# A kernel's first block: modulation's products moved into attention, gate tiles into the joined stage, GpSimd's products to VectorE

### Which function is being tuned?

```python
def token_shift_mix(z, mu):
    prev = jnp.pad(z, ((0, 0), (1, 0), (0, 0)))[:, :-1]
    return z + (prev - z) * mu

def rwkv7_branch(z, mu, w0, w_up, a0, a_up, k_k, k_a, r_k, ln_g, ln_b):
    z = token_shift_mix(z, mu)
    r, k, v, g, wd, ad = split_cols(z, RWKV_COLS)
    ...
    w = jnp.exp(-DECAY_SCALE * jax.nn.sigmoid((w0 + jnp.tanh(wd) @ w_up).astype(f32)))
    a = jax.nn.sigmoid((a0 + ad @ a_up).astype(f32))
    kk = k * per_head(k_k)
    kk = kk / jnp.maximum(jnp.linalg.norm(kk, axis=-1, keepdims=True), 1e-12)
    k = k * (1.0 + (a - 1.0) * per_head(k_a))
    ...                                        # the recurrence over the tokens
    bonus = jnp.sum(r * k * r_k.astype(f32), axis=-1, keepdims=True) * v
    return ((y + bonus) * jax.nn.silu(g.astype(f32))).astype(z.dtype)
# dilated_branch: softmax over the three groups' log-sum-exps weights their outputs, times silu(gate)
# after the branches: x = x + concat(y_a, y_b, y_c) @ w_out
```

### What does the change do?

- Attention's side tiles are now the two of v and the one of decay and rate, in two slots instead of four and one bank instead of two. The other two slots hold one unit of the modulation's weights (one slot instead of three); all twelve units are multiplied in attention, and VectorE takes their sums there.
- The three gate tiles are projected in the joined stage. ScalarE copies their sums; behind its exponentials it makes `(1 - mu) * z`, and VectorE adds `mu * prev`.
- GpSimd has no work in the joined stage. Its three products (k by its scale, the normalised k by the rate, that by the growth) stand in VectorE's order.
- The diagonals and the maximum of the joined stage lie in the raw buffer's first tiles, since h is still read; the output projection's weights have two slots instead of three.

```diff
@@ -345,7 +345,7 @@
 
-ADA_ROUNDS, ADA_STRIPS, ADA_SLOTS = 3, 4, 3
+ADA_ROUNDS, ADA_STRIPS, ADA_SLOTS = 3, 4, 1
 ADA_K = KT // DEPTH
@@ -362,8 +362,8 @@
 
-    def load(self, sp):
-        for i in range(ADA_ROUNDS * ADA_K):
+    def load(self, sp, first, last):
+        for i in range(first, last):
             if i >= ADA_SLOTS:
@@ -400,11 +400,11 @@
 
-    def load(self, sp):
-        for j, (weights, _) in enumerate(self.tiles):
+    def load(self, sp, first=0, last=None):
+        for j in range(first, len(self.tiles) if last is None else last):
             if j >= self.slots:
                 sp.wait_ge(self.s["side_done"], j - self.slots + 1)
-            sp.dma_start(self.ring[:, j % self.slots], weights).then_inc(self.s["side_landed"][j % self.slots], 16)
+            sp.dma_start(self.ring[:, j % self.slots], self.tiles[j][0]).then_inc(self.s["side_landed"][j % self.slots], 16)
@@ -609,12 +609,29 @@
         with phase(nc, scores_ready=0, bank_free=0, max_ready=0, exp_done=0, probs_ready=0, transposed=0,
-                   probs_t_ready=0, pv_done=0, out_done=0, dve=0, beside=0, between=0, **SideProjection.SEMAPHORES) as (block, s):
+                   probs_t_ready=0, pv_done=0, out_done=0, dve=0, beside=0, between=0, **SideProjection.SEMAPHORES,
+                   **(SideModulation.SEMAPHORES if ada else {})) as (block, s):
             side.attach(s)
+            if ada:
+                ada.attach(s)
+            units = lambda i: ADA_ROUNDS * ADA_K * min(i, n) // n
+            tiles = len(side.tiles)
+            if ada:
+                begin = lambda j: n * j // tiles
+                tile_of = lambda i: max(j for j in range(tiles) if begin(j) <= i)
+                within = lambda i, j: side.kt * (i - begin(j)) // (begin(j + 1) - begin(j))
+                side_share = lambda i: side.products if i >= n else side.kt * tile_of(i) + within(i, tile_of(i))
+            side_mid = lambda i: (side_share(i) + side_share(i + 1)) // 2
 
...
             def _(sp):
-                side.load(sp)
+                if ada:
+                    side.load(sp, 0, 2)
+                    ada.load(sp, 0, ADA_ROUNDS * ADA_K // 2)
+                    side.load(sp, 2)
+                    ada.load(sp, ADA_ROUNDS * ADA_K // 2, ADA_ROUNDS * ADA_K)
+                else:
+                    side.load(sp)
@@ -631,7 +648,10 @@
                         last.then_inc(s["scores_ready"], 1)
-                    side.multiply(pe, (side_share(i) + side_share(i + 1)) // 2)
+                    if not ada or side_share(i) % side.kt:
+                        side.multiply(pe, side_mid(i))
+                    if ada:
+                        ada.multiply(pe, units(i + 1))
                     if 2 <= i <= n + 1:
@@ -687,6 +707,8 @@
                 for i in range(n + 3):
+                    if ada and i and units(i) // ADA_K > units(i - 1) // ADA_K:
+                        ada.take(dve, units(i) // ADA_K - 1)
                     if i < n:
@@ -858,7 +880,10 @@
                                      out=by_residue(od[:, g, :], t), gate=None))
-        side = SideProjection(nc, M, [mixed(j) for j in range(early, N_R)], KT, h, ring, 4, (6, 7))
+        rest = [*range(early, R_G), R_WA]
+        side = SideProjection(nc, M, [mixed(j) for j in rest], KT, h, ring, 2, (6,))
+        slot = ring[:, 2:4].rearrange("p u k c -> p (u k c)").rearrange("p (g n) -> p g n", n=S)
+        ada = SideModulation(nc, M, w_ada, M.cols("c_part"), ada_rows, slot, 7)
@@ -996,13 +1022,13 @@
 
-def combine_and_prepare(nc, M, dg, od, maxima, sums, y, room, z, at, bt, kt_, bonus, end_decay, up, ada, side, sbt, col):
+def combine_and_prepare(nc, M, dg, od, maxima, sums, y, room, z, at, bt, kt_, bonus, end_decay, up, gates, side, raw, sbt, col):
 
...
     r, k, v = z[:, R_R:R_R + 3, :], z[:, R_K:R_K + 3, :], z[:, R_V:R_V + 3, :]
-    keep, lse = sbt("keep", [P, RP]), sbt("lse", [P, 24])
+    keep, lse, stay = sbt("keep", [P, RP]), sbt("lse", [P, 24]), sbt("stay", [P, RP])
     logw, cum, rate, tmp, grow = (sbt(x, [P, RP, S]) for x in ("logw", "cum", "rate", "tmp", "grow"))
@@ -1010,14 +1036,14 @@
                tanh_done=0, raised=0, sig_done=0, kk_made=0, squares=0, normed=0, root=0, inv_norm=0, kk_spread=0,
-               kk_ready=0, log_ready=0, exps=0, scale_ready=0, k_ready=0, rated=0, grown=0, rk_ready=0, rk_summed=0, dve=0,
-               **SideModulation.SEMAPHORES, **SideProjection.SEMAPHORES) as (block, s):
-        ada.attach(s)
+               kk_ready=0, log_ready=0, exps=0, scale_ready=0, rk_ready=0, rk_summed=0, stay_ready=0, gate_raw=0, gate_kept=0,
+               gate_landed=2, gate_done=0, dve=0, **SideProjection.SEMAPHORES) as (block, s):
+        gates.attach(dict(side_landed=s["gate_landed"], side_done=s["gate_done"], side_taken=s["gate_raw"]))
         side.attach(s)
...
         def _(sp):
-            ada.load(sp)
+            gates.load(sp)
             side.load(sp)
@@ -1029,6 +1055,7 @@
                                  stop=True).then_inc(s["raised"], 1)
+            gates.multiply(pe, KT)
             for g in range(3):
@@ -1041,15 +1068,15 @@
                                  stop=True).then_inc(s["normed"], 1)
-            ada.multiply(pe, ADA_K)
+            gates.multiply(pe, 2 * KT)
             pe.wait_ge(s["inv_norm"], 1)
...
                                  stop=True, tile_position=(32 * j, 0)).then_inc(s["kk_spread"], 1)
-            ada.multiply(pe, ADA_ROUNDS * ADA_K)
-            pe.wait_ge(s["ada_taken"], ADA_ROUNDS)
+            gates.multiply(pe, gates.products)
             pe.wait_ge(s["combined"], 3)
+            pe.wait_ge(s["gate_raw"], RP)
             side.multiply(pe, side.products // 2)
@@ -1068,6 +1095,8 @@
                 nc.scalar.activation(tmp[:, j, :], at[:, j, :], ACT.Square).then_inc(s["squares"], 1)
+            act.wait_ge(s["stay_ready"], 1)
+            gates.take(act, 1)
             act.wait_ge(s["group_spread"], 6)
@@ -1078,24 +1107,18 @@
             nc.scalar.activation(logw[:, :, :], logw[:, :, :], ACT.Exp, scale=-DECAY_SCALE).then_inc(s["exps"], 1)
-
-        @block.gpsimd
-        def _(pool):
-            pool.wait_ge(s["scale_ready"], RP)
-            nc.gpsimd.tensor_tensor(k, k, bt[:, :, :], ALU.mult).then_inc(s["k_ready"], 1)
-            pool.wait_ge(s["kk_ready"], RP)
-            pool.wait_ge(s["k_ready"], 1)
-            nc.gpsimd.tensor_tensor(bt[:, :, :], at[:, :, :], rate[:, :, :], ALU.mult).then_inc(s["rated"], 1)
-            pool.wait_ge(s["exps"], 2)
-            pool.wait_ge(s["rated"], 1)
-            nc.gpsimd.tensor_tensor(bt[:, :, :], bt[:, :, :], grow[:, :, :], ALU.mult).then_inc(s["grown"], 1)
-            pool.wait_ge(s["grown"], 1)
+            gates.take(act, RP)
+            for j in range(RP):
+                act.wait_ge(s["gate_raw"], j + 1)
+                nc.scalar.activation(z[:, R_G + j, :], raw[:, R_G + j, 1:S + 1], ACT.Identity,
+                                     scale=stay[:, j:j + 1]).then_inc(s["gate_kept"], 1)
 
...
             own.mark(V.tensor_scalar(keep[:, :], M.cols("k_a"), -1.0, 1.0, ALU.mult, ALU.add))
+            V.tensor_scalar(stay[:, :], M.cols("mu")[:, R_G:R_G + RP], -1.0, 1.0, ALU.mult, ALU.add).then_inc(s["stay_ready"], 1)
             for j in range(RP):
@@ -1113,6 +1136,8 @@
             V.tensor_tensor(logw[:, :, :], cum[:, :, :], logw[:, :, :], ALU.subtract).then_inc(s["log_ready"], 1)
+            dve.wait_ge(s["scale_ready"], RP)
+            own.mark(V.tensor_tensor(k, k, bt[:, :, :], ALU.mult))
             dve.wait_ge(s["first_ready"], 1)
@@ -1121,7 +1146,6 @@
             V.reciprocal(norms, norms).then_inc(s["inv_norm"], 1)
-            ada.take(dve, 0)
             dve.wait_ge(s["share_exp"], 1)
@@ -1131,27 +1155,31 @@
                 own.mark(V.tensor_tensor(share[:, g, :], share[:, g, :], total, ALU.mult))
-            ada.take(dve, 1)
             own.settle()
...
                 V.tensor_tensor(y[:, 5 + g, :], share[:, g, :], dg[:, g, :], ALU.mult).then_inc(s["combined"], 1)
-            ada.take(dve, 2)
-            dve.wait_ge(s["k_ready"], 1)
             for j in range(RP):
...
             dve.sem_inc(s["rk_ready"], 1)
+            dve.wait_ge(s["kk_ready"], RP)
+            own.mark(V.tensor_tensor(bt[:, :, :], at[:, :, :], rate[:, :, :], ALU.mult))
             dve.wait_ge(s["exps"], 3)
...
             own.mark(V.tensor_copy(end_decay[:, :, :], tmp[:, :, CH - 1:S:CH]))
-            dve.wait_ge(s["rated"], 1)
-            own.mark(V.scalar_tensor_tensor(out=at[:, :, :], in0=at[:, :, :], scalar=-1.0, in1=logw[:, :, :],
+            own.step(V.scalar_tensor_tensor(out=at[:, :, :], in0=at[:, :, :], scalar=-1.0, in1=logw[:, :, :],
                                             op0=ALU.mult, op1=ALU.mult))
+            own.mark(V.tensor_tensor(bt[:, :, :], bt[:, :, :], grow[:, :, :], ALU.mult))
+            for j in range(RP):
+                dve.wait_ge(s["gate_kept"], j + 1)
```

(47 more changed lines are left out.)

### What does the profiler show before the change?

One profiled execution on the slowest core, in us unless ns is written; L12 is line 12 of the kernel. 1 busy time (PEld: TensorE's weight loads), 2 busy tenths in 40 slices (PEclk: granted clock), 3 DMA queues, 4 the chain that ended last, 5 costly groups with the idle time before them and its releaser, 6 DMA issues. The chain is left out here.

```text
span 2718.5 us, 44595 instructions
## 1 busy us (share of the span) xinstructions
PE 2357.4 (87%) x18814; PEld 1273.8 (47%) x18814; DVE 1015.9 (37%) x1798; ACT 468.4 (17%) x855; POOL 243.9 (9%) x180
## 2 busy tenths in 40 slices
PE   7988969968989886987887987889979759999998
PEld 3643428623464342853443433588634444444443
DVE  1176675231037666523214541554320141111112
ACT  1021421011102241101212241221110101011000
POOL 0113110000020401000004620300000000000000
PEclk9989979989999997998898997999989869999999
DMA  4121050021302123002101101100031239999996
GB/s 149 51 70 62 9 205 3 22 78 43 108 21 88 51 75 131 18 7 93 47 31 62 39 24 51 44 4 19 18 124 62 79 158 393 422 422 422 422 422 280
DMA packets 59427, 328.12 MB, mean 121 GB/s; under 512 B 6768, under 2 KB 9328, under 8 KB 30064
## 3 DMA queue, kind: packets, MB, share of 16 engines
q1 hardware_dynamic: 59248, 325.56, 30.9%
HBM read 320.82 MB, written 4.72 MB: 120 GB/s over the span
## 5 line engine op out<-in xcount | busy, mean ns | idle before, releaser
L418 PE MATMUL ps<-store,side_ring 128*128 128x512 f32 x928 | 455.0, 624 | 20.9 <-DMA side_ring<-in_w_rwkv 6.6
L418 PEld LDWEIGHTS ps<-store,side_ring 128*128 128x128 f32 x928 | 167.2, 195 | 204.5 <-issue 180.2
L2175 PE MATMUL ps<-expert_ring,xe 128*64 128x512 f32 x1024 | 223.1, 593 | 1.5 <-DVE xe L2236 1.5
L333 PE MATMUL ps<-store,side_ring 128*128 128x512 f32 x384 | 168.4, 601 | 1.9 <-DVE store L299 1.9
L2175 PEld LDWEIGHTS ps<-expert_ring,xe 128*64 128x64 f32 x1024 | 73.8, 137 | 148.0 <-issue 148.0
L333 PEld LDWEIGHTS ps<-store,side_ring 128*128 128x128 f32 x384 | 74.1, 194 | 95.0 <-issue 92.2
L1446 PE MATMUL ps<-store,weight_ring 128*128 128x512 f32 x256 | 112.0, 593 | 1.9 <-DVE store L299 1.9
L2200 PE MATMUL ps<-expert_ring,store 128*64 128x512 f32 x512 | 111.6, 594 | 0.0
L1962 PE MATMUL ps<-store,weight_ring 128*128 128x512 f32 x224 | 99.2, 606 | 10.6 <-DMA weight_ring<-in_w_merge 10.6
L2228 DVE SCALAR_TENSOR_TENSOR x<-ps,mod,x 128x512 f32<-128x512 f32 x72 | 54.0, 751 | 124.3 <-PE ps L2163 118.8
L546 DVE COPY attn_tok<-ps 128x456 f32<-128x456 f32 (+1 forms) x12 | 6.2, 519 | 234.8 <-PE ps L536 234.8
(11 more groups left out here) (404 smaller groups left out, 3893.0 us busy)
## 6 DMA issues: line engine op xcount, KB each, us to landing
expert_ring<-in_w_expert SPq DMA_DIRECT2D x192, 1024.0 KB, 15.1
raw<-in_w_ada SPq DMA_DIRECT2D x24, 1024.0 KB, 6.2
side_ring<-in_w_attn SPq DMA_DIRECT2D x34, 512.0 KB, 3.9
side_ring<-in_w_rwkv SPq DMA_DIRECT2D x26, 512.0 KB, 3.6
weight_ring<-in_ple_gate SPq DMA_DIRECT2D x16, 512.0 KB, 3.9
side_ring<-in_w_conv SPq DMA_DIRECT2D x12, 512.0 KB, 3.6
store<-in_w_merge SPq DMA_DIRECT2D x10, 512.0 KB, 3.9
weight_ring<-in_w_merge SPq DMA_DIRECT2D x3, 1536.0 KB, 6.5
```

The costliest lines, as they stand in the source:

```text
L333: last = nc.tensor.matmul(ps[:, u, :], ring[:, u, k, :], src[:, k, :], start=(k == 0), stop=(k == kt - 1))
L418: ins = self.nc.tensor.matmul(self.ps[:, self.banks[j % banks], :], self.ring[:, j % self.slots, k, :], self.src[:, k, :], start=(k == 0), ...
L2175: last = nc.tensor.matmul(ps[w, 2 * ep + half, :], xe[:, ep, k, :], ring[:, unit % SLOTS, k2, S * half:S * half + S], start=(k == 0), stop ...
```

### How long did it take before?

| | us |
|---|---|
| three executions | 2715.25, 2716.81, 2718.9 |
| median | 2716.81 |
| the profiled execution's own time | 2720.53 |
| its span | 2718.5 |
| share of the span: PE, DVE, ACT, POOL | 87%, 37%, 17%, 9% |
| attention, first layer: first score products to the last mixing | 248.8 to 339.0 |
| joined stage, first layer: first to last instruction | 340.7 to 416.5 |
| TensorE busy in 340 to 389 us, and granted clock | 27.0 of 49.0, 0.70 |
| TensorE busy in 389 to 417 us, and granted clock | 23.6 of 28.0, 0.88 |
| TensorE busy in 290 to 315 us, and granted clock | 25.0 of 25.0, 1.00 |

### What was predicted before the run?

VectorE and its joins with TensorE were taken to set the joined stage's end. Two layers of 10 us there plus 3 us in attention sum to 26 us, so 2691, stated as 2692 us, between 2677 and 2710.

### Did it help?

The kernel needs nearly the same time, 0.47% less.

| | before | after |
|---|---|---|
| median of 20 executions, us | 2719.02 | 2704.97 |
| ratio, 95% interval | | 0.9953 [0.9944, 0.9962] |
| span of the profiled execution | 2718.5 | 2701.1 (second profile 2704.2) |
| attention, layer 1 and layer 2 | 91.9, 91.9 | 100.9, 98.5 (second profile 99.1, 94.7) |
| joined stage, layer 1 and layer 2 | 78.5, 78.6 | 66.3, 65.5 (second profile 65.2, 66.4) |

What follows compares the result with a forecast made beforehand.

Steps and rivals of the forecast that it cites:

- 10 us per layer from the joined stage: Joined stage: join about 9 us earlier, and with a somewhat better TensorE clock a gain of 10 us per layer.
- 3 us per layer from attention: Attention: 10 us less TensorE work, about 8 us given back to loads, part unseen; 3 us gained per layer.
- GpSimd's products hold VectorE's three share products (the weights of the dilated outputs) up by 6.4 us per layer: Joined stage, before the last modulation take: share products took 8.34 us beside GpSimd, 1.88 alone; 6.4 us freed.
- The join, where the output products start, comes about 9 us earlier: Joined stage: freed share products, modulation wait and takes, and gate tile, against VectorE's product of k; about 9 us earlier.
- VectorE's other new work fits into its wait for the bonus sums: Joined stage: VectorE's new work besides the product of k (about 1.9 us) fits into that wait.
- The one more microsecond from a better clock behind the join: Joined stage: join about 9 us earlier; a somewhat better TensorE clock makes the stage's gain 10 us.
- Three gate tiles find room on TensorE in the joined stage: Joined stage: the gate tiles, 26 us, find TensorE idle 22 of its first 49 us, without modulation takes holding it.
- TensorE has 10 us less to do in attention: Attention: TensorE loses three side tiles of 8.6 us each and gains twelve units of 1.3 us; 10 us less work.
- One slot for the modulation's weights gives back about 8 us, part of it unseen: Attention: each unit waits for a whole load, estimated 5.3 us alone, jobs following at about 4 us; about 8 us back.
- Two banks for the side tiles become one, at no cost: Attention: the prediction counted nothing for the side tiles' one bank.
- The clock: Joined stage: a somewhat better TensorE clock was part of its 10 us gain; attention's 3 us had no clock term.
- The way to a slower kernel that the prediction named: One-slot loads of 7 us or more outlast attention by 8 us, half-clock gate tiles take 6 us: 2725 us; slower 0.08.

### Why the prediction had the direction and half the size

The prediction was 2692 us, 25 us less than the 2716.8 us of before, out of 10 us per layer from the joined stage and 3 us per layer from attention. The kernel took 2704.97 us, 14 us less than the 2719.02 us of before in the same series, ratio 0.9953. The time lies inside the stated range of 2677 to 2710; the gain was put too high, by attention.

**The main cause.** The joined stage lost 12.6 us per layer (78.5 to 66.3 and 78.6 to 65.5 us), a little more than was forecast. Attention, which was to lose 3 us per layer, grew by 6.4 (91.9 to 100.9 and 98.5, and to 99.1 and 94.7 in a second profile). TensorE waits there for two things that it did not wait for before, 7.8 us for the modulation's loads into the one slot and 4.2 us for the side tiles' one bank. With a second slot for the modulation's weights alone, attention took 90.9 and 93.2 us; with ScalarE's copy of a finished side tile ahead of its exponentials alone, 92.3 and 94.9; with both 87.0 and 83.9 us, below the kernel before, and the kernel took 2674.6 us (7 us of that from the same copy in the second block's attention).

In attention forecast and measurement lie 9.4 us per layer apart. By these three runs, one profile each: the lighter work gave 6.5 us with both waits gone (91.9 to 85.4) and not 10; the slot cost 6.3 us, of the 7 counted; the bank, counted as nothing, cost 4.7 us; and having both cost 1.9 us more than the two alone.

Step by step:

- *GpSimd's products hold VectorE's three share products (the weights of the dilated outputs) up by 6.4 us per layer.* The size was right: 8.34 us became 1.89. A second place was missed: VectorE's scans of the decays fell from 6.67 to 3.45 us. But with only GpSimd's products moved and the modulation left in the joined stage, the stage got 2.9 us shorter and the kernel did not change (0.9998 [0.9984, 1.0013]): VectorE then waited 8.6 us for the modulation's last sums, whose unit waited for its load. So the loads of the modulation were the next limit. How much of the 12.6 us its leaving would give with GpSimd still at work is not shown, as no run moved the modulation alone.
- *The join, where the output products start, comes about 9 us earlier.* It came 12.0 us earlier, from 48.8 to 36.8 us behind the stage's first activation; the 3.2 us of the scans, which were not counted, are about the difference.
- *VectorE's other new work fits into its wait for the bonus sums.* Right: that wait fell from 5.89 to 0.31 us. The one more microsecond from a better clock behind the join did not come: from the output products' start to VectorE's last addition of them it is 26.4 us before (389.46 to 415.81) and 26.2 after (387.67 to 413.89).
- *Three gate tiles find room on TensorE in the joined stage.* Right: its busy time up to the join rose only from 27.0 to 31.8 us, as the modulation's units had left, with 7.1 us per gate tile, and VectorE idled 1.2 us behind the first, where 2 us were counted.
- *TensorE has 10 us less to do in attention.* Busy time fell from 81.3 to 72.9 us once both waits were gone, and the stage became 6.5 us shorter, so 10 was too much even then. In the kernel after the busy time fell only to 79.1 and 76.0, with products behind several waits at half clock.
- *One slot for the modulation's weights gives back about 8 us, part of it unseen.* The size was right: waits for loads are 7.8 us in each layer (8.4 and 6.6 in the second profile), and the second slot made the stage 6.3 us shorter. A load alone was estimated at 5.3 us and took 4.8. In the kernel before, TensorE is busy 43.0 of 43.0 us between 290 and 333 us, so a wait there moves the end, and from the eighth unit on the round trip of load and unit (6.0 to 6.4 us; with two slots units followed at 4.4 to 5.9) sets the pace of the jobs.
- *Two banks for the side tiles become one, at no cost.* Nothing was counted for this, and it is the step that failed. The next tile's first product waits for ScalarE's copy, which stands behind that job's exponentials: 4.2 us of waits per layer. Moving the copy alone made attention 4.7 us shorter, and moving it where there was a second slot 6.6 us.
- *The clock.* A price for it was put into the joined stage only. Attention's granted clock fell from 0.95 to 0.88 and 0.90 (0.88 and 0.94 in the second profile). Both of its levels stand side by side in the trace: two records of a side product take 1.02 us at 2.4 GHz and 2.05 us, at 1.2 GHz, right behind the 3.1 us wait for the bank. The Trainium skill, "TensorE: Matmul & The Clock Gate", in its section on oscillation in real kernels, describes waits between short groups of products that put the engine back to the lower clock. The trace agrees in both layers of the first profile (2.05 and 2.04 us behind the wait); in the second profile's second layer the same 3.1 us wait was followed by a side product of 1.10 us, and there attention took 94.7 us.

The way to a slower kernel that the prediction named was loads of 7 us or more in the single slot, and gate tiles at half clock. The loads took 4.8 us. Attention grew by 6.4 us, near the 8 us that it gave, but from the bank and the clock as much as from the loads, and the gate tiles took nothing back.

What stays open: how much of the lower clock belongs to which wait, as no run holds the clock and removes the wait. The same kernel's attention took 94.7 to 100.9 us, and the kernel before's code 88.6 us once beside three times 91.9, so single profiles size each cost to a few microseconds only; the order of the runs and the waits missing from their traces are firmer.

### What carries over to other kernels?

When independent work is moved between the steps of a pipelined stage, add to its busy time the round trip of each buffer that it now has only one of: a weight slot (load plus use) and a PSUM bank (the products, and the place of the draining copy in its engine's order). Where the engine was busy without gaps, these waits moved the end of the stage, and some were followed by products at half clock. And where VectorE is slowed by GpSimd, look at what its next join waits for before counting the whole relief: here it shortened the stage by 2.9 us alone, and by 12.6 together with the modulation's leaving.

### What did the runs show of the hardware?

- A VectorE operation with two SBUF inputs that began while a GpSimd operation ran did not end before it. The three share products of the kernel before, each 0.68 us alone, took 8.34 us beside GpSimd's 3.81 and 3.68 us (375.76 to 379.44); the last ended at 379.98, 0.54 us behind it. The scans, 1.2 us each alone, took 6.67 us beside its 4.31 us. With GpSimd's operations moved they took 1.89 and 3.45 us. GpSimd's second product, then counts, and shortest, median and longest ns, by line in the kernel before:

```profile
375.76 3.68 POOL L1091 TENSOR_TENSOR rw_b<-rw_b,grow 128x1536 f32<-128x1536 f32 x1
```

```profile
L1133 DVE TENSOR_TENSOR tables<-tables x6: 681/3897/3917, 371.6 to 1038.2; 128x512 f32<-128x512 f32 x6
```

```profile
L1113 DVE TENSOR_TENSOR_SCAN cum<-consts,logw x6: 1192/1214/4418, 349.1 to 1016.7; 128x512 f32<-128x512 f32 x6
```

  Two of three products and one of three scans take a GpSimd operation's time and the others their own. The Trainium skill, "SBUF — State Buffer", in "SBUF: two separate sides", calls the pair of ports between the two engines an exclusive lock held for a whole instruction; the trace agrees.
- A load of 1 MB, issued by SyncE, landed 4.8 us after its issue when it was alone in its slot (median of 24), and 6.2 us with three slots. The Trainium skill, "DMA: Bandwidth & Descriptors", section "Bandwidth", gives 6.15 us for 1 MB issued from GpSimd; for the loads here the measured 4.8 us decides.
